# Prompt attention: fp32 score products replaced by three products of high and low parts

**Trace summary.** How to read it: one execution, slowest core, us unless ns; L and a number is a source line. 1 busy time by engine, 2 the same in 40 slices (tenths; PEclk the granted TensorE clock), 3 DMA queues, 4 the chain that set the end, 5 groups by cost and what they waited for, 6 DMA issues and landing times. The chain is left out here.

```text
span 1704.9 us, 33399 instructions
## 1 busy us (share of the span) xinstructions
PE 1618.9 (95%) x13064; PEld 1486.9 (87%) x13064; DVE 964.9 (57%) x1489; ACT 691.6 (41%) x1349; POOL 674.9 (40%) x360
## 2 busy tenths in 40 slices
PE   7999998889999999799999999999999999999999
PEld 7999996658999997466667999978899999999999
DVE  7667768997211652377763265532255688888100
ACT  5434337876312332255554334333323344344211
POOL 3334445994443332055544320022244344444443
PEclk9999998998999999889999999999999999999999
DMA  4222225662224543050004235445333222222233
GB/s 168 87 78 93 90 98 201 205 198 100 99 86 153 162 141 140 16 183 27 0 1 161 103 103 220 145 148 212 123 107 129 79 94 86 97 88 86 90 90 119
DMA packets 62848, 196.37 MB, mean 115 GB/s; under 512 B 7748, under 2 KB 20548, under 8 KB 59332
## 3 DMA queue, kind: packets, MB, share of 16 engines
q1 hardware_dynamic: 61588, 193.58, 33.3%
q10 hardware_dynamic: 1168, 1.53, 0.3%
HBM read 173.95 MB, written 22.14 MB: 115 GB/s over the span
## 5 line engine op out<-in xcount | busy, mean ns | idle before, releaser
L271 POOL TENSOR_TENSOR mm_ring<-mm_raw,mm_ring 128x1024 fp32r<-128x1024 f32 x153 | 377.5, 2468 | 682.1 <-ACT mm_ring L244 544.0
L244 ACT CAST mm_ring<-mm_raw 128x1024 fp32r<-128x1024 f32 x160 | 167.7, 1049 | 487.5 <-PE up_pp L283 228.8
L283 PE MATMUL up_pp<-h,mm_ring 128*128 128x260 f32 x2112 | 254.5, 283 | 2.6 <-DVE h L3194 2.0
L283 PEld LDWEIGHTS up_pp<-h,mm_ring 128*128 128x128 f32 x2112 | 254.0, 188 | 3.0 <-issue 3.0
L283 PE MATMUL ssd_pp<-h,ssd_ring 128*128 128x260 f32 x1680 | 204.2, 284 | 1.5 <-POOL ssd_ring L271 1.5
L283 PEld LDWEIGHTS ssd_pp<-h,ssd_ring 128*128 128x128 f32 x1680 | 203.5, 190 | 1.7 <-issue 1.7
L271 POOL TENSOR_TENSOR ssd_ring<-mixed,ssd_ring 128x1024 fp32r<-128x1024 f32 x40 | 97.5, 2439 | 147.4 <-ACT ssd_ring L244 139.3
L283 PE MATMUL up_pp<-act_t,mm_ring 128*128 128x260 f32 x1056 | 127.2, 282 | 2.7 <-POOL mm_ring L271 2.7
L283 PEld LDWEIGHTS up_pp<-act_t,mm_ring 128*128 128x128 f32 x1056 | 126.9, 188 | 2.9 <-issue 2.9
L283 PE MATMUL nq_pp<-h,mm_ring 128*128 128x260 f32 x960 | 119.9, 285 | 1.5 <-DVE nq_swapped L1515 1.5
L283 PEld LDWEIGHTS nq_pp<-h,mm_ring 128*128 128x128 f32 x960 | 117.1, 188 | 2.4 <-DVE nq_swapped L1515 1.7
(11 more groups left out here) (451 smaller groups left out, 2889.7 us busy)
## 6 DMA issues: line engine op xcount, KB each, us to landing
mm_raw<-in_w_up SPq DMA_DIRECT2D x44, 512.0 KB, 3.6
mixed<-in_w_ssd SPq DMA_DIRECT2D x40, 512.0 KB, 3.2
mem_ring<-in_mem_kv SPq DMA_DIRECT2D x16, 1024.0 KB, 5.7
mm_raw<-in_w_ssd_merge SPq DMA_DIRECT2D x24, 512.0 KB, 3.3
mm_raw<-in_w_mkv_qm SPq DMA_DIRECT2D x24, 512.0 KB, 3.3
mm_raw<-in_w_qk SPq DMA_DIRECT2D x20, 512.0 KB, 3.4
sc_seg<-cum_rows SPq DMA_DIRECT2D x16, 512.0 KB, 5.9
mixed<-in_ssd_state SPq DMA_DIRECT2D x16, 512.0 KB, 4.8
```

The source lines that it names most:

```text
L244: act.copy(self.ring[:, b % 2, 0], self.raw[:, b % 2]).then_inc(self.high, 1)
L271: pool.tensor_tensor(self.ring[:, u, 1], self.raw[:, u], self.ring[:, u, 0].bitcast(F32), ALU.subtract).then_inc(self.low, 1)
L283: last = pe.matmul(out(n), self.ring[:, b % 2, wn, k], x[:, xn, chunk + k, part], start=start and k == 0 and wn + xn == 0, stop=stop and k ...
```

**Starting point.**

| what | value |
| --- | --- |
| time, median of 3 runs | 1709.38 us (1704.48 to 1713.64) |
| profiled execution: its time, its span | 1706.67 us, 1704.9 us |
| TensorE busy over the span | 1618.9 us (95%) |
| VectorE, ScalarE, GpSimd busy over the span | 964.9, 691.6, 674.9 us |
| 800 to 820 us (inside the stage): TensorE, VectorE, ScalarE, GpSimd busy | 18.97, 14.94, 11.95, 9.46 us; granted clock 1.00 |
| 712 to 720 us (its start): TensorE, VectorE, ScalarE, GpSimd busy | 4.92, 3.90, 1.69, 1.14 us; granted clock 0.50 |
| first and last score product start at | 715.1 and 878.6 us |

**Reference program.**

```python
def nsa_attend(q, gates, q_pos0, kc, vc, ks, vs, kw, vw, kw_pos0):
    scale = NSA_HEAD_DIM ** -0.5
    def block(args):
        ...
        s_c = jnp.einsum('bqkgd,bnkd->bkgqn', qb, kc) * scale      # compressed keys
        p_c = masked_softmax(s_c, kc_end[None, :] <= t[:, None])
        o_c = jnp.einsum('bkgqn,bnkd->bqkgd', p_c.astype(vc.dtype), vc)
        ...
        s_s = jnp.einsum('bqkgd,bkqmd->bkgqm', qb, k_sel) * scale  # selected keys
        p_s = masked_softmax(s_s, (pos_s <= t[:, None])[:, :, None])
        o_s = jnp.einsum('bkgqm,bkqmd->bqkgd', p_s.astype(v_sel.dtype), v_sel)
        ...
        s_w = jnp.einsum('bqkgd,bskd->bkgqs', qb, k_win) * scale   # window keys
        p_w = masked_softmax(s_w, mask_w)
        o_w = jnp.einsum('bkgqs,bskd->bqkgd', p_w.astype(v_win.dtype), v_win)
        return gb[..., 0:1] * o_c + gb[..., 1:2] * o_s + gb[..., 2:3] * o_w
```

**Modification.** Queries are copied unscaled by ScalarE into an F32R buffer (the high part); VectorE (first group) or GpSimd (later groups) subtracts that from the query to get the low part. Keys are scaled and split the same way at the start of the stage, ScalarE writing the high and VectorE the low part; so are the compressed keys, padded from 31 to 32 columns. Each score product becomes three: high by high, high by low, low by high. The parts lie in buffers that hold nothing live at this time; one of them is the ring that the next stage's first weight pieces land in, so these loads wait until all scores are made.

```diff
...
             dve.tensor_tensor(kct[:], n[:], t2[:], ALU.add)
 
-def attend_prompt(nc, d, c, qk, vr, gates, kct, vcp, ot, kt_sel, vt, v_landed, following):
+def attend_prompt(nc, d, c, qk, vr, gates, kct, vcp, ot, kt_sel, vt, v_landed, following, dead):
 
...
     G = 3 * HEADS
     with ExitStack() as ctx:
         s = Stage(nc, ctx)
-        qs = s.sb("ap_qs", [P, 2, SEQ])
+        CT, WIDE = KV * NCP, NCP + 1
+        qs = s.sb("ap_qs", [P, 2, SEQ], F32R)
+        k_high = s.over("ap_k_high", [P, PAIRS, 2, SEQ], F32R, dead[0])
+        k_low = [s.over(f"ap_k_low{ch}", [P, 2, SEQ], F32R, dead[1 + ch]) for ch in range(PAIRS)]
+        q_low = s.over("ap_q_low", [P, 2, SEQ], F32R, dead[3])
+        ct_split = s.over("ap_ct_split", [P, 2, KV, WIDE], F32R, dead[3] + 8 * SEQ)
         pr = s.sb("ap_pr", [P, 2, 2, OFF[TT]])
         pc = s.sb("ap_pc", [P, 2, 2, TT, NCP])
         pt = s.sb("ap_pt", [P, 2, 2, SEQ])
...
         evac_a, evac_d, summed, written, dve_order = (s.sem("ap_" + x) for x in (
             "evac_a", "evac_d", "summed", "written", "dve"))
         windows, walled = s.sem("ap_windows"), s.sem("ap_walled")
+        q_ready, ct_ready, k_first, k_ready = (s.sem("ap_" + x) for x in ("q_ready", "ct_ready", "k_first", "k_ready"))
         table = s.sb("ap_table", [1, DEC * PAGES], I32)
         table_landed, pages_landed = s.sem("ap_table_landed"), s.sem("ap_pages_landed")
         block = ctx.enter_context(nc.Block())
...
                                          max_val=d["pool_sel_v"].shape[0] - 1)
                     sp.dma_start(vt[:, q, g, :], d["pool_sel_v"][bass.ds(page, 1)].rearrange("a p n -> (a p) n")
                                  ).then_inc(v_landed, 16)
+            sp.dma_start(d["out_win_k"], d["win_k_rows"]).then_inc(windows, 16)
+            sp.dma_start(d["out_win_v"], d["win_v_rows"]).then_inc(windows, 16)
+            sp.wait_ge(scored, GQ * PAIRS * NJ)
             for b in range(2):
                 following.load_piece(sp, 0, b)
-            sp.dma_start(d["out_win_k"], d["win_k_rows"]).then_inc(windows, 16)
-            sp.dma_start(d["out_win_v"], d["win_v_rows"]).then_inc(windows, 16)
             sp.wait_ge(windows, 32)
             sp.wait_ge(pages_landed, 16 * DEC * PAGES)
 
...
         def _(pool):
             def copy(g, ch):
 
-                pool.tensor_tensor(qs[:, ch, :], at(qk, g + ch * GQ)[:, PROMPT],
-                                   c["neg_scale"][:].broadcast_to([P, SEQ]), ALU.mult).then_inc(copied, 1)
+                pool.wait_ge(q_ready, g * 2 + (ch + 1))
+                pool.tensor_tensor(q_low[:, ch, :], at(qk, g + ch * GQ)[:, PROMPT], qs[:, ch, :].bitcast(F32),
+                                   ALU.subtract).then_inc(copied, 1)
 
             def scale(g, ch, j):
                 v = g * 2 + ch
...
             def turn(g, first, last):
                 for ch in range(PAIRS):
                     if not last:
-                        pool.wait_ge(scored, g * (2 * NJ) + (ch + 1) * NJ)
                         copy(g + 1, ch)
                     if not (last and ch == PAIRS - 1):
                         for j in range(1, NJ):
...
         def _(pe):
             ident = c["ident"]
 
-            def score(g, ch, j, first=False):
+            SPLITS = ((0, 0), (0, 1), (1, 0))
+
+            def score(g, ch, j, first=False, new_keys=False):
 
                 n = g * (2 * NJ) + (ch * NJ + j)
+                q_parts, k_parts = (qs, q_low), (k_high[:, ch], k_low[ch])
                 if j == 0:
                     pe.wait_ge(copied, g * 2 + (ch + 1))
+                    if first:
+                        pe.wait_ge(ct_ready, 3)
+                elif new_keys:
+                    pe.wait_ge(k_ready, ch * 2 + JOBS[j][1][-1] + 1)
                 if not (first and j < 2):
                     pe.wait_ge(exped, n - 1)
                 if j == 0:
                     for i in range(TT):
-                        for h in range(2):
-                            half, u = slice(h * HD, (h + 1) * HD), 2 * ch + h
-                            mm = pe.matmul(psS[:, slot(ch, j), h, i * 32:i * 32 + NCP], qs[half, ch, i * P:(i + 1) * P],
-                                           kct[half, u * NCP:(u + 1) * NCP], start=True, stop=True)
+                        for qn, kn in SPLITS:
+                            for h in range(2):
+                                half, u = slice(h * HD, (h + 1) * HD), 2 * ch + h
+                                mm = pe.matmul(psS[:, slot(ch, j), h, i * WIDE:(i + 1) * WIDE],
+                                               q_parts[qn][half, ch, i * P:(i + 1) * P],
+                                               ct_split[half, kn, u, :], start=qn + kn == 0, stop=qn == 1)
                 else:
                     i, bs = JOBS[j]
                     for m in range(len(bs)):
...
                             pe.matmul(of_scores(ch, j)[:, h, m, i * P:(i + 1) * P], eye[:], wall[:], start=m == 0,
                                       stop=False, skip_group_check=True)
                     for m, b in enumerate(bs):
-                        for h in range(2):
-                            half = slice(h * HD, (h + 1) * HD)
-                            mm = pe.matmul(of_scores(ch, j)[:, h, m, :], qs[half, ch, i * P:(i + 1) * P],
-                                           qk[half, NQ + 2 * b + ch, 0:width(j)], start=False,
-                                           stop=m == len(bs) - 1, skip_group_check=True)
+                        for qn, kn in SPLITS:
+                            for h in range(2):
+                                half = slice(h * HD, (h + 1) * HD)
+                                mm = pe.matmul(of_scores(ch, j)[:, h, m, :], q_parts[qn][half, ch, i * P:(i + 1) * P],
+                                               k_parts[kn][half, b, 0:width(j)], start=False,
+                                               stop=m == len(bs) - 1 and qn == 1, skip_group_check=True)
                 mm.then_inc(scored, 1)
 
             def turn_weights(g, ch, j, first=False):
...
             for j in range(NJ):
                 if j == 1:
                     pe.wait_ge(walled, 2)
-                score(0, 0, j, first=True)
+                score(0, 0, j, first=True, new_keys=True)
 
             def turn(g, first, last):
                 for ch in range(PAIRS):
                     for j in range(NJ):
                         turn_weights(g, ch, j, first=first and ch == 0)
                         if not (last and ch == PAIRS - 1):
-                            score(*on(g, ch), j)
+                            score(*on(g, ch), j, new_keys=first and ch == 0)
                         if j:
                             values(g, ch, j - 1, first=first)
                         elif ch:
...
                 dve.wait_ge(summed, g * (2 * NJ) + (ch + 1) * NJ)
                 dve.tensor_copy(at(ot, g + ch * GQ)[:, PROMPT], pso[:, ch, :]).then_inc(written, 1)
 
-            for ch in range(2):
-                dve.tensor_scalar(qs[:, ch, :], at(qk, ch * GQ)[:, PROMPT], c["neg_scale"][:, 0:1], None, ALU.mult).then_inc(
-                    copied, 1)
+            def low_of_query(ch):
+                dve.wait_ge(q_ready, ch + 1)
+                dve.tensor_tensor(q_low[:, ch, :], at(qk, ch * GQ)[:, PROMPT], qs[:, ch, :].bitcast(F32),
+                                  ALU.subtract).then_inc(copied, 1)
+
+            def low_of_keys(ch, b):
+                dve.wait_ge(k_first, ch * 2 + b + 1)
+                dve.scalar_tensor_tensor(out=k_low[ch][:, b, :], in0=qk[:, NQ + 2 * b + ch, PROMPT],
+                                         scalar=c["neg_scale"][:, 0:1], in1=k_high[:, ch, b, :].bitcast(F32),
+                                         op0=ALU.mult, op1=ALU.subtract).then_inc(k_ready, 1)
+
+            low_of_query(0)
+            dve.wait_ge(ct_ready, 2)
+            dve.scalar_tensor_tensor(out=ct_split[:, 1, :, 0:NCP], in0=kct[:, 0:CT].rearrange("p (u n) -> p u n", u=KV),
+                                     scalar=c["neg_scale"][:, 0:1], in1=ct_split[:, 0, :, 0:NCP].bitcast(F32), op0=ALU.mult,
+                                     op1=ALU.subtract).then_inc(ct_ready, 1)
+            low_of_keys(0, 0)
             for j in range(NJ):
                 shift(0, 0, j, first=True)
+                if j == 0:
+                    low_of_keys(0, 1)
+                if j in (3, 4):
+                    low_of_keys(1, j - 3)
+                if j == 5:
+                    low_of_query(1)
                 if j == 2:
                     weigh_compressed(0, 0)
                 if j == 3:
...
                 rows, w = (slice(0, NCP), SEQ) if j == 0 else (slice(0, P), len(JOBS[j][1]) * width(j))
                 act.copy(pt[rows, slot(ch, j), 0, 0:w], pst[rows, 0, 0:w]).then_inc(evac_a, 1)
 
+            def high_of_query(g, ch):
+                act.copy(qs[:, ch, :], at(qk, g + ch * GQ)[:, PROMPT]).then_inc(q_ready, 1)
+
```

(25 more changed lines are left out.)

**Effect.** The edit hardly moved the run time (+0.28%).

The changed kernel takes 1713.76 us (median of 19 runs, 1708.52 to 1720.26), against 1709.39 us for the kernel before in the same runs. The ratio (changed over before) is 1.0028, 95% interval 1.0017 to 1.0039: about 4.8 us slower by the ratio, small but clear of zero. The profiled execution took 1712.44 us, with a span of 1710.7 us.

A forecast was written before the change was run, and what follows sets the result against it. The prediction took TensorE to bound the stage and summed -1.6 us on TensorE, +3.5 for ScalarE's copy and +3 at the start to +5 us: 1714 us, range 1702 to 1725.

The forecast's parts named there:

- The stall: In rounds with a following query group, ScalarE's new 0.58 us copy ahead of the evacuation lengthens TensorE's wait: 3.5 us lost.
- The products: Score jobs on TensorE: wide ones save about 0.7 us a round, compressed scores take 0.5 more; 1.6 us saved in all.
- The start: At the stage's beginning, four key splits and one compressed-key split on VectorE, about 0.8 us each; 3 us exposed.
- The later weight loads: Loads of the next stage's first weight pieces, which now wait for all scores, have a round of slack.
- The way to the other side: Strongest opposite outcome: ScalarE's copy hidden, three products at column rate, 1 us a round saved, beginning paid: 1704 us.

**Why the prediction came out right, and which of its terms did not.**

The forecast was 1714 us, a small loss, and 1713.76 us was measured. Its three terms were: 1.6 us saved on TensorE, 3.5 us lost behind a new ScalarE copy, 3 us lost at the start. That the sum came within 0.3 us of the measured time is luck: the first term was too small, and costs that none of them holds, a dip of TensorE's granted clock and its later return to full at the start, made up for it in the profiled execution. Below, a round is one of the eight passes over seven score jobs that make up the stage; a turn is TensorE's transposition of a job's weights, and the stall is its wait before the third job's turn, while ScalarE evacuates an earlier one.

**The main cause is the place of ScalarE's copy of the next queries.** It stands between an exponential for which ScalarE has just waited 3.8 us and the evacuation that TensorE waits for. On the kernel before, moving that copy alone from GpSimd to ScalarE, with fp32 products and the old start, cost 9.7 us (ratio 1.0057, 1.0039 to 1.0075); in the changed kernel, moving it two jobs later took the ratio from 1.0028 (1.0017 to 1.0039) to 1.0003 (0.9988 to 1.0017). So without the longer stall that the copy makes, the change is worth nothing that can be measured, either way. The start costs about as much as the products save, as the terms below show; with the table load that stands first there moved back the time was 1712.60 us (1.0012, 0.9996 to 1.0029), not clear of either kernel.

- *The stall.* Forecast: 0.58 us in each of six rounds. TensorE's stall was 0.60 to 0.80 us in the kernel before, 1.21 to 1.40 us there with the copy alone moved to ScalarE; and 0.86 to 1.04 us in the changed kernel, 0.40 to 0.53 us there with the copy moved. The mechanism and its size per round, about half a microsecond, held.
- *What the term left out.* A longer stall is sometimes followed by a dip of TensorE's granted clock to half, which lengthens the round by about 1.5 us. Over rounds 2 to 6 of the profiled executions, there was no dip in ten rounds with stalls up to 0.80 us (the kernel before, and the changed one with the copy moved), five in twenty with 0.85 to 1.05 us, and six in ten with 1.1 to 1.4 us. Each of the eleven dips began 0.3 to 1.3 us after such a stall had ended. So the copy alone cost more than 6 x 0.58 us: in its profiled execution a round without a dip grew by 0.6 us, each of the three with a dip by 2.2 us, and the stage by 7.81 us.
- *The products.* Forecast: 0.2 us a round on TensorE, as what the wide jobs save (0.7 us) goes to the compressed scores (0.5). Measured: 0.69 us saved there, 0.43 lost here, and TensorE's score jobs fell from 6.53 to 6.27 us a round, 0.26. The worth of a round was larger: with the copy out of the way rounds 2 to 7 shrank by 0.38 to 0.47 us each against the kernel before, 2.45 us together, and the last one of the changed kernel, which has no copy, by 0.56 us. The rest is a shorter stall: in that last round it fell from 0.60 to 0.34 us, and with one fp32 product put back into the changed kernel it was 0.60 us and the round 21.00 us again. That kernel took about 6 us more than the changed one (1.0062 against 1.0028), dips included. So this term was too small: the saving in the rounds is real, and the copy ate it.
- *The start.* Forecast: 3 us, as key splits on VectorE are exposed. The size held and the reason was wrong. With the four key splits left out the time stayed at 1714.48 us and the first score came as late, 4.61 us after the compressed keys. What grew is the chain ahead of the first score, from 2.21 to 4.61 us: table load 1.28 us, query copy 0.62, query split 0.69, compressed-key split 0.34 (the one split of the forecast that was exposed), one after the other, where before VectorE scaled the queries while ScalarE loaded its table. Moving the load behind the first copies took 4.61 - 3.33 = 1.28 us off that chain. Another 0.7 us lies between the first score and the first turn. The sum, 3.1 us, is about what the products save in the rounds (2.45 us), and the kernel with the copy moved, 1710.14 us, ends level.
- *The later weight loads.* The next stage's first weight pieces now wait until all scores are made. Forecast: hidden. The turn that opens the last round lies 15.76 us ahead of the next stage's first product before and after: held.
- *The way to the other side.* Forecast: 1704 us if the copy is hidden and the products save 1 us a round. Hiding the copy gave 1710.14 us, for the products save about 0.4 us a round. In the timeline of the changed kernel, products of 256, of 128 and of 32 columns all follow each other every 0.055 to 0.06 us, so a narrow job pays for each of its products and not for its columns (that weight loads set this spacing, as the forecast took it, no run shows): the 128-column job grew from 0.64 to 0.81 us, the compressed scores from 1.01 to 1.44 us.

In the one profiled execution the stage grew by 190.02 - 183.14 = 6.88 us: 2.40 to the first score, 0.69 to the first turn, 3.08 in the first round, 1.49 in a round with a dip, and -0.78 in the others. The 3.08 us is not a fixed cost of the change: five other kernels with its start, or nearly its start, had first rounds of 23.14 to 25.88 us. It goes with the clock: in that execution TensorE was back at full clock at 747 us, 35 us after the compressed keys, and before at 738 us, 25 us after them, though the changed kernel's TensorE had no idle stretch above 0.3 us from 729 us on. The four with first rounds of 23.14 to 23.53 us were back 28 to 29 us after them, the one with 25.88 us 35 us after them. The three kernels with fp32 products had the clock at full once within 15 us of the compressed keys (from 720.99 to 724.40 us in the kernel before); of those with three products none had, save the one whose TensorE was filled with two more products at the start, and that lost it again. What decides the moment of return was not settled, nor whether the three products delay it.

**What to carry to other kernels.**

A short operation on an engine that is 60% busy (11.95 of 20 us here) can cost its whole length on the bottleneck when it is put right behind the wait that ends last; read the bottleneck's stall back to its releaser, and put new work behind the operation that it waits for, not ahead of it. A saving on the bottleneck is worth its length only as long as no stall grows beside it. When work moves to another engine at the start of a stage, look at what that engine does first: here a 1.28 us table load, free before, stood ahead of the first product.

**What the runs showed of the hardware.**

Of TensorE's two clock levels, 1.2 and 2.4 GHz (0.50 and 1.00 of the granted clock), the lower one appeared in the middle of a stage in which the engine is busy 95% of the time (121.25 of 127.46 us over rounds 2 to 7 of the changed kernel), behind single stalls of 0.85 to 1.4 us, as from 787.95 to 791.36 us of the changed kernel, behind a stall that ended at 786.79 us. It followed some of these stalls and not others (11 of 30), and none of ten stalls up to 0.80 us. The stretch before, the one with the dip and the one behind it:

```profile
780.00:786.00 6.00, 5.74 (x59) 3.94 (x56) 4.72 (x11) 2.04 (x9) 3.48 (x3) 1.00 0.00 0
786.00:792.00 6.00, 5.21 (x37) 4.02 (x38) 4.50 (x9) 3.69 (x10) 1.27 (x1) 0.72 0.01 3
792.00:798.00 6.00, 6.00 (x69) 4.82 (x69) 4.00 (x9) 3.49 (x12) 3.43 (x2) 1.00 0.01 1
```

The Trainium skill, page "TensorE: Matmul & The Clock Gate", section "What's actually happening", says that the throttled state is the default and activity releases it; the filled start agrees, where the clock rose to full at 714.52 us behind two otherwise useless products that began at 711.65 us, and fell at 721.35 us, in a stall of 1.52 us that followed one of 1.23 us. The changed kernel shows that it is not all: its TensorE was at work from 729 us on and stayed at half until 746.99 us.

Over the 19 runs of the changed kernel the shortest span (1706.4 us) had a mean granted clock of 0.975, the longest (1718.2 us) 0.964: the spread from run to run goes with the clock.

Two VectorE operations in the chain that feeds the stall took longer while GpSimd worked. The same two, at the start of the changed kernel's stage with GpSimd idle and in a round with it busy:

```profile
720.31 0.17 DVE L2005 TENSOR_SCALAR ap_mc<-ap_mc 128x8 f32<-128x8 f32 x1
720.52 0.42 DVE L2007 TENSOR_TENSOR ap_pc<-ap_pc,ap_mc 128x248 f32<-128x248 f32 x1
...
805.96 0.71 DVE L2005 TENSOR_SCALAR ap_mc<-ap_mc 128x8 f32<-128x8 f32 x1
806.71 1.21 DVE L2007 TENSOR_TENSOR ap_pc<-ap_pc,ap_mc 128x248 f32<-128x248 f32 x1
```

The Trainium skill, page "SBUF — State Buffer", section "SBUF: two separate sides", says that VectorE and GpSimd share a port pair, which a GpSimd operation, or a VectorE operation in certain modes or with two inputs from SBUF, locks for its whole length. The rows fit that, 0.17 against 0.71 us and 0.42 against 1.21 us, but whether the first of the two operations needs the pair is not shown, and no run took GpSimd's work away.
